# Twelve norms: the squares of eight tiles are added on VectorE, and TensorE sums two tiles instead of eight

**Profile.** One profiled execution on the slowest core, in us unless ns is written; L12 is line 12 of the kernel. 1 busy time (PEld: TensorE's weight loads), 2 busy tenths in 40 slices (PEclk: granted clock), 3 DMA queues, 4 the chain that ended last, 5 costly groups with the idle time before them and its releaser, 6 DMA issues. The chain is left out here.

```text
span 2235.8 us, 40323 instructions
## 1 busy us (share of the span) xinstructions
PE 2042.2 (91%) x16333; PEld 1918.5 (86%) x16333; DVE 1334.6 (60%) x2007; ACT 1014.3 (45%) x1486; POOL 17.3 (1%) x36
## 2 busy tenths in 40 slices
PE   7998899999795899998899988889989999798998
PEld 6987889999795799997798868889978988597998
DVE  5835666767575666765745545565557354555554
ACT  5634555555466555554461034444446300544443
POOL 0000000000000000000000000000000000000000
PEclk9999999999898999999999978999999899698999
DMA  7520546667442377764230004445533100153553
GB/s 277 188 94 1 179 180 254 257 259 263 174 151 95 140 264 261 261 258 149 96 114 18 1 1 156 166 150 193 200 111 137 56 1 1 57 188 114 189 191 130
DMA packets 43881, 333.92 MB, mean 149 GB/s; under 512 B 4864, under 2 KB 4992, under 8 KB 5504
## 3 DMA queue, kind: packets, MB, share of 16 engines
q1 hardware_dynamic: 38592, 277.89, 34.1%
q0 software_dynamic: 4608, 50.33, 6.0%
q10 hardware_dynamic: 576, 4.19, 0.5%
HBM read 331.35 MB, written 1.05 MB: 149 GB/s over the span
## 5 line engine op out<-in xcount | busy, mean ns | idle before, releaser
L458 DVE TENSOR_TENSOR w_lo<-raw,w_hi 128x1024 fp32r<-128x1024 f32 x526 | 639.8, 1225 | 530.7 <-ACT w_hi L451 520.4
L451 ACT ACTIVATE w_hi<-raw 128x1024 fp32r<-128x1024 f32 x526 | 554.1, 1060 | 680.1 <-PE unit L476 401.7
L474 PE MATMUL unit<-h_hi,w_hi 128*128 128x256 f32 x2656 | 751.5, 283 | 36.6 <-DVE h_lo L385 21.5
L475 PE MATMUL unit<-h_lo,w_hi 128*128 128x256 f32 x2656 | 745.1, 281 | 0.0
L476 PE MATMUL unit<-h_hi,w_lo 128*128 128x256 f32 x2656 | 744.8, 280 | 0.0
L474 PEld LDWEIGHTS unit<-h_hi,w_hi 128*128 128x128 f32 x2656 | 508.7, 192 | 46.4 <-issue 38.1
L476 PEld LDWEIGHTS unit<-h_hi,w_lo 128*128 128x128 f32 x2656 | 507.1, 191 | 0.0
L475 PEld LDWEIGHTS unit<-h_lo,w_hi 128*128 128x128 f32 x2656 | 506.6, 191 | 0.2
L474 PE MATMUL acc<-mv_hi,w_hi 128*128 128x256 f32 x1488 | 425.1, 286 | 55.2 <-DVE mv_lo L524 36.5
L475 PE MATMUL acc<-mv_lo,w_hi 128*128 128x256 f32 x1488 | 420.4, 283 | 0.0
L476 PE MATMUL acc<-mv_hi,w_lo 128*128 128x256 f32 x1488 | 420.1, 282 | 0.0
(11 more groups left out here) (294 smaller groups left out, 2047.3 us busy)
## 6 DMA issues: line engine op xcount, KB each, us to landing
raw<-w_in SPq DMA_DIRECT2D x263, 1024.0 KB, 4.8
ada_ring<-ada_in POOLq DMA_DIRECT2D x32, 1536.0 KB, 8.5
con<-con_in ACTq DMA_DIRECT2D x1, 1424.0 KB, 6.9
keep<-gates_in ACTq DMA_DIRECT2D x1, 1280.0 KB, 5.5
par<-par_in ACTq DMA_DIRECT2D x1, 1261.0 KB, 14.8
x<-x_in SPq DMA_DIRECT2D x1, 1024.0 KB, 5.9
out<-x SPq DMA_DIRECT2D x4, 256.0 KB, 2.3
con<-con_in ACTq DMA_DIRECT2D x1, 130.0 KB, 6.0
```

The costliest lines, as they stand in the source:

```text
L451: act(half(w_hi, c, k), raw[c % RAW][:, CW // 2 * k:CW // 2 * (k + 1)], ACT.Copy).then_inc(S("high_parts"), 1)
L458: tt(half(w_lo, c, k), raw[c % RAW][:, CW // 2 * k:CW // 2 * (k + 1)], half(w_hi, c, k).bitcast(f32), ALU.subtract).then_inc(S("chunk_spli ...
L474: mm(out, w, m, start=first, stop=False)
L475: mm(out, w, ml, start=False, stop=False)
```

**Old kernel.**

| what | value |
|---|---|
| time, median of 3 | 2234.75 us |
| profiled execution: its own time | 2237.54 us |
| profiled execution: span | 2235.8 us |
| TensorE busy | 2042.2 us (91%) |
| VectorE busy | 1334.6 us (60%) |
| ScalarE busy | 1014.3 us (45%) |
| the norms' matmuls (line 370), 192 records | 57.6 us busy |
| load of the parameters, issue to landing | 14.8 us |
| first norm: rstd step (line 361) starts | 15.36 us |
| norm after the recurrent mixer: last split on VectorE ends | 735.32 us |
| norm after the recurrent mixer: rstd step starts | 736.63 us |

**Reference program.**

```python
def rmsnorm(x, w):
    xf = x.astype(jnp.float32)
    y = xf * lax.rsqrt(jnp.mean(xf * xf, axis=-1, keepdims=True) + EPS)
    return (y * w.astype(jnp.float32)).astype(x.dtype)
...
x = x + rmsnorm(m, norm_mix_post[i])      # first two blocks, after each mixer and each net
h = rmsnorm(x, norm_ffn_pre[i])           # before each mixer and each net
...
h = rms_norm(x, norm1_g[l]) * (1.0 + sc1) + sh1    # last two blocks, twice each
```

**Change tried.** The squares stay on ScalarE. VectorE then adds tiles 2 and 3, 4 and 5, 6 and 7 onto tiles 0 and 1 of `h`, in three additions of 128x512, each waiting for the one before. TensorE waits for the last of them and multiplies two tiles with the ones. The additions stand at the head of VectorE's part of each norm, `dve_h` or `dve_post`.

```diff
@@ -364,19 +364,29 @@
 
         def pe_norm(pe, name):
             n = NI[name]
-            for q in range(4):
-                pe.wait_ge(S("squares"), 4 * n + q + 1)
-                for t in (2 * q, 2 * q + 1):
-                    last = mm(misc[0][:, 0:T], ones, h[:, t, :], start=(t == 0), stop=(t == 7))
+            pe.wait_ge(S("square_parts"), n + 1)
+            for t in range(2):
+                last = mm(misc[0][:, 0:T], ones, h[:, t, :], start=(t == 0), stop=(t == 1))
             last.then_inc(S("square_sums"), 1)
 
+        def dve_squares(dve, link, name):
+
+            n = NI[name]
+            for q in range(1, 4):
+                dve.wait_ge(S("squares"), 4 * n + q + 1)
+                ins = tt(h[:, 0:2, :], h[:, 0:2, :], h[:, 2 * q:2 * q + 2, :], ALU.add)
+                if q < 3:
+                    link(ins)
+            ins.then_inc(S("square_parts"), 1)
+
         def x_ready(eng, name):
 
             return lambda q: eng.wait_ge(S("x_ready"), 4 * XU[name] + q + 1)
 
-        def dve_h(dve, name, tiles):
+        def dve_h(dve, link, name, tiles):
 
             u = 4 * HU[name]
+            dve_squares(dve, link, name)
             dve.wait_ge(S("rstd_ready"), NI[name] + 1)
 
             def low(q):
@@ -398,16 +408,17 @@
                 ac.wait_ge(S("h_exact"), u + q + 1)
                 act(h_hi[:, s, :], h[:, s, :], ACT.Copy).then_inc(S("h_hi_done"), 1)
 
-        def dve_pre(dve, name, weight):
+        def dve_pre(dve, link, name, weight):
 
             def tiles(q):
                 for t in (2 * q, 2 * q + 1):
                     ins = stt(h[:, t, :], x[:, t, :], weight(t), rstd[:, :], ALU.mult, ALU.mult)
                 return ins
-            dve_h(dve, name, tiles)
+            dve_h(dve, link, name, tiles)
 
         def dve_post(dve, link, name, weight, source):
 
+            dve_squares(dve, link, name)
             dve.wait_ge(S("rstd_ready"), NI[name] + 1)
             for q in range(4):
                 s = tmp[:, 2 * (q % 2):2 * (q % 2) + 2, :]
@@ -2136,19 +2147,19 @@
             dve.wait_ge(S("par_loaded"), 16)
             dve.wait_ge(S("x_loaded"), 16)
             block1 = lambda name, l: (lambda t: pr(name, 8 * l + t))
-            dve_pre(dve, "mix_pre0", block1("mix_pre", 0))
+            dve_pre(dve, link, "mix_pre0", block1("mix_pre", 0))
             epoch(dve_split, dve, 0)
             dve_ssd(dve, link)
             ahead(dve_split, dve, END["ssd_out"] - 1)
             dve_post(dve, link, "mix_post0", block1("mix_post", 0), acc8)
-            dve_pre(dve, "ffn_pre0", block1("ffn_pre", 0))
+            dve_pre(dve, link, "ffn_pre0", block1("ffn_pre", 0))
             dve_ffn(dve, 0, link)
             ahead(dve_split, dve, END["ffn0"] - 1)
             dve_post(dve, link, "ffn_post0", block1("ffn_post", 0), acc8)
-            dve_pre(dve, "mix_pre1", block1("mix_pre", 1))
+            dve_pre(dve, link, "mix_pre1", block1("mix_pre", 1))
             dve_lru(dve, link)
             dve_post(dve, link, "mix_post1", block1("mix_post", 1), R["m"])
-            dve_pre(dve, "ffn_pre1", block1("ffn_pre", 1))
+            dve_pre(dve, link, "ffn_pre1", block1("ffn_pre", 1))
             dve_mod(dve, link, 0)
             dve_ffn(dve, 1, link)
             ahead(dve_split, dve, END["ffn1"] - 1)
```

**Predicted.** Each norm was taken as bound by a chain: squares, TensorE's sum, ScalarE's small steps, VectorE's scaling. Delays of 13.8, 2.3, 5.2, 1.9 and 4.6 us summed to 27.8 us, giving 2262 us, range 2250 to 2272.

**Outcome.** Change in run time: +1.5%.

The changed kernel takes 2291.56 us, the median of ten executions (2259.83 to 2316.21), against 2238.02 us before (2228.40 to 2263.45, ten executions). The ratio is 1.0154, with an interval of 1.0094 to 1.0214: slower. The prediction of 2262 us, range 2250 to 2272, had the direction and missed the median by 30 us. The ratio and its interval leave out the executions that lie furthest above the lowest, so they give a smaller difference (0.0154 x 2238 = 34.5 us) than the medians do (53.5 us). The profiled execution of the changed kernel took 2299.02 us.

What follows compares the result with a forecast made beforehand.

Steps and rivals of the forecast that it cites:

- the first one: First norm: VectorE waits for the parameters, so the additions start near 16 us instead of 9; about 4.6 us.
- accumulator norms: Three norms reading the accumulators: additions wait for the last weight split; 4.6 us later each, 13.8 us together.
- the norm after the recurrent mixer: This one norm starts its additions at 735.32 us; about 2.3 us later.
- four directly behind one of these last two kinds: In these four norms the additions wait for the last x update; 5.2 us later together.
- three behind a residual: Additions wait for the weight split; the last norm's rstd step moves from 2046.19 to about 2046.8; 1.9 us together.
- VectorE's program order: At each norm, it decides whether the additions start behind the squares; they come after work VectorE has queued ahead.
- three linked additions: Added on VectorE in each norm: three additions of 128x512, 0.69 us for one, 2.2 us in line.
- the four remaining records: TensorE's matmuls left per norm, of sixteen taking 3.72 us: 1.13 us, with 1.7 us allowed after longer idle time.
- nearly all of it counts: Over all norms: TensorE, 91% busy, waits for h after each; 27.8 us, little absorbed by weights split ahead.
- the way to the other side: Additions overlap the squares, norms shorten by about 1.5 us on eight occasions, 2223 us; faster by over 0.5%: 0.04.

Runs made afterwards that it cites:

- the filled kernel: The changed kernel plus 36 matmuls whose result nobody reads, in TensorE's short waits between about 146 and 160 us; 2273.78 us median, ratio 1.0152.

**Why the prediction was right in direction and too low.**

The main cause of the slowdown is where the new additions stand in VectorE's program, behind weight splits, x updates and a wait for the parameters. With the same additions moved ahead of the splits and of that wait, in eight of the twelve norms, the ratio went from 1.0154 (1.0211 in a second job) to 1.0029, with an interval of 0.9992 to 1.0066. In the traces, with one long stretch at half clock taken out that only one of them has, the eleventh norm's rstd step came 35.5 us later than before with the change and 8.9 us later with the additions moved: the place is worth 26.6 us of 35.5. (The 8.9 us: 1670.51 - 1644.67 = 25.8 us, less 16.9 us by which that trace's shift grows in the state-space mixer between its first two norms, most of it where its clock stood at half.) The place does not explain the whole of the median: 53.5 us lie between the medians, 34.3 us between traces compared like for like, and the rest lies within what such stretches outside the norms cost (40.2 us between two executions of the changed kernel).

The forecast took the norms in five kinds: the first one; three that read a projection's sums from the accumulators (accumulator norms); the norm after the recurrent mixer; four directly behind one of these last two kinds; and three behind a residual.

- That VectorE's program order decides when the additions start: right. In all three accumulator norms the additions started with no gap behind the weight split (302.10 us in the first, where the split ran from 299.83 us for 2.36 us).
- That three linked additions take 2.2 us: right, 2.14 us.
- That the four remaining records take 1.1 us, and up to 1.7 us after a longer idle time: too low. In all twelve norms they took 2.04 to 2.08 us, behind 7.5 to 9.3 us of idle TensorE in eleven of them, where the granted clock read 0.5 (the first norm has no reading). This is the mis-sized term of the sum. It lifts an accumulator norm from the forecast 4.6 us to 5.2 us, a norm directly behind another from 1.3 to between 1.9 and 2.3 us, the norm after the recurrent mixer from 2.3 to 2.9 us, and the last norm, behind a residual, from 0.6 to 1.2 us. The first norm came out at 4.8 to 5.2 us, against 4.6, though the terms named for it (additions from 16 us, 2.2 us, 1.1 to 1.7 us, against 15.36 us before) give only 3.9 to 4.5.
- That the three norms behind a residual all lose 0.6 us, as worked out for the last of them: too low for a second reason. They lost 2.9, 1.4 and 1.2 us. In the first of them TensorE's old sum had run at full clock, and its rstd step had come 1.3 us behind the split, not 3.0 us as in the last.
- That nearly all of it counts, and the sum is 27.8 us: the first holds, the sum is too low. Norm by norm the twelve came to 37.5 us. Like for like 34.3 us of it reach the end (the shorter trace of the changed kernel is 24.9 us longer than that of the kernel before, which has a stretch worth 9.4 us that the other lacks). The ratio gives 34.5 us; that it comes so near is partly chance, since its executions hold such stretches too. From the 2234.75 us on which the forecast stood, 2234.75 + 34.3 would have been 2269 us, still inside the range of 2250 to 2272.
- The rest up to the median of 2291.56 us is the step that was missing: the forecast took the other stages to run as they had. The same changed program ran once in 2260.7 us and once in 2297.4 us by its profiles. The difference lies in three places outside the norms where TensorE worked at a granted clock of 0.5 (1.2 GHz) in one execution and mostly at 1.0 (2.4 GHz) in the other: 21.0 us in the state-space mixer and 9.8 and 9.4 us in the last two blocks. The Trainium skill, page "TensorE: Matmul & The Clock Gate", section "Part 1: The HAM clock gate", says that the chip's watch over TensorE is free-running and does not start anew with a kernel. The two profiles, 36.7 us apart with one program, fit with that; no run here shows the watch itself.
- The times of before spread as well (2228.40 to 2263.45 us over ten executions, 2233.17 to 2269.68 over seventeen), and its one trace holds such a stretch. The three times that were known beforehand, within 10 us, did not show the spread. Whether the change makes such stretches more frequent is open. The times point that way: of the kernel before 29 of 50 executions lie within 10 us of the lowest of their series, of the changed kernel 4 of 16. The stretch in the state-space mixer was in one of two profiles of the changed kernel, in that with the additions moved and in that with only the first norm changed, and not in the profiles of before, of the filled kernel, of the one with TensorE's old work put back and of the one that sums two tiles only.
- That additions overlapping the squares would shorten the norms and give 2223 us, the way to the other side: the order was put right in the run with the additions moved, and it came to 2247.24 us against 2236.33 us. Even with the additions left out and only two tiles summed the kernel took 2247.53 us against 2244.93 us (ratio 1.0020, 0.9983 to 1.0058). No gain shows in the times, though one trace of each lies 7.5 us apart: in the norms directly behind another TensorE's shorter sum stands at the end of an idle time of about 8 us, takes 2.07 us at half clock, and costs back 4.6 us in all.

Of the 35.5 us, 4.3 us fell away in the trace of a kernel in which TensorE's old sums were put back in front of the wait. So the half clock behind an idler TensorE is a part of the cost, at least an eighth, since in two of the three accumulator norms the four records still took 2.07 us there. The greater part, 31.2 us, stayed.

**What to carry to other kernels.**

An engine at 60% has room on average, but a new instruction starts only where it stands in that engine's program: look at what is queued ahead of it at that place, and put it ahead of work that nobody is waiting for. Work taken from TensorE at the end of a chain can save less than its old duration, since what is left is done after a longer idle time: price it at the half-clock rows (here four records took 2.07 us, not 1.13). Price each place from its own rows, not three places from one. Before a forecast is built on a few times, see in the profile before which stretches outside the change ran at half clock, and how much a step there is worth.

**What was not expected of the hardware.**

The granted clock fell to 0.5 (1.2 GHz) at 160.4 us in the changed kernel's first profile without a long pause of TensorE: in the 14 us before, it was busy for 8.69 us and its longest gap was 1.01 us. It then stayed at 0.5 for 47.8 us, in which the profile has TensorE busy without a gap, on small matmuls of 128 columns each. The second profile has 8.94 us of work in the 14 us before, the trace of the kernel before again 8.69 us, and in both the clock stayed at 1.0. So a stretch can cost 21 us or nothing with the same program.
